# Retention on a hybrid encoder layer: values centred and held stationary, group norm and gate with features on partitions

## The edit

The value projection is centred in place, head by head, once for all tokens (`centre_values`, at piece 13), so that the product has mean zero over a head's features. The values become the stationary operand and the decayed scores the moving one: for a pair of heads, 8 matmuls of up to 512 columns, the two heads on the two halves of the output partitions. ScalarE squares the result out of PSUM; one matmul by a block matrix of 1/64 gives the variance, already spread over the features of each head; ScalarE adds the epsilon and takes the root, VectorE the reciprocal of all 512 columns, the product with the gate and the product with the result. The four transposes are gone. The gate's projection (group 6, two pieces) is made with features on partitions.

```diff
-            TOK = {2: vtok[:, 0, :, :], 5: vtok[:, 1, :, :], 6: cg[:], 9: vtok[:, 2, :, :]}
+            TOK = {2: vtok[:, 0, :, :], 5: vtok[:, 1, :, :], 9: vtok[:, 2, :, :]}
...
+                if g == 6:
+                    return cg[:, 2 * b + j, :], pz[j][:]
...
 # TensorE
-                    k, r = divmod(s - 4, 2)
+                    k, r = divmod(s - 3, 2)
                     if r == 0 and 0 <= k < KB:
-                        pe.wait_ge(c_y, k + 1)
-                        wait_over(pe, c_lo, k)
+                        pe.wait_ge(c_q, k + 1)
                         if k == 0:
+                            pe.wait_ge(c_ones, 4)
                             pe.wait_ge(b_lo, KB)
-                        y_turn(o_c, k).then_inc(c_tp, 1)
+                        else:
+                            pe.wait_ge(c_sq, k)
+                        nc.tensor.matmul(ps_y[:], over_head[:], sq_c[:], start=True, stop=True).then_inc(c_v, 1)
...
                         if k:
-                            pe.wait_ge(c_o, k)
+                            pe.wait_ge(c_y, k)
                         else:
+                            pe.wait_ge(c_mid, 1)
                             pe.wait_ge(b_o, KB)
-                        for e in range(2):
-                            for i in range(T):
-                                o = (e * T + i) * HD
-                                for j in range(i + 1):
-                                    p = C_OFF[j] + (i - j) * P
-                                    last = nc.tensor.matmul(ps_ob[:, o:o + HD], pd[e][:, p:p + P],
-                                                            vtok[:, CV, j, (2 * k + e) * HD:(2 * k + e + 1) * HD],
-                                                            start=(j == 0), stop=(j == i))
+                        for j in range(T):
+                            for e in range(2):
+                                p = C_OFF[j]
+                                last = nc.tensor.matmul(ps_ob[e * HD:(e + 1) * HD, j * P:N],
+                                                        vtok[:, CV, j, (2 * k + e) * HD:(2 * k + e + 1) * HD],
+                                                        pd[e][:, p:p + N - j * P], start=(j == 0), stop=(j == T - 1))
                         last.then_inc(c_pv, 1)
...
 # ScalarE
+                        act.wait_ge(c_pv, k + 1)
+                        wait_over(act, c_y, k)
+                        nc.scalar.activation(sq_c[:], ps_ob[:], ACT.Square).then_inc(c_q, 1)
...
-                        nc.scalar.activation(var[:, k, :], var[:, k, :], ACT.Sqrt).then_inc(c_sq, 1)
+                        nc.scalar.activation(sq_c[:], ps_y[:], ACT.Sqrt, bias=gn_eps[:]).then_inc(c_sq, 1)
...
 # VectorE
-                    do.after(nc.vector.tensor_reduce(m, o, AX_X, ALU.add))
-                    do.after(nc.vector.tensor_scalar(m, m, 1.0 / HD, None, ALU.mult))
-                    do.after(nc.vector.tensor_tensor(o, o, m.unsqueeze(2).to_broadcast(wide), ALU.subtract))
-                    do.after(nc.vector.tensor_tensor(sq_c[:], o, o, ALU.mult))
-                    do.after(nc.vector.tensor_reduce(v, sq_c[:], AX_X, ALU.add))
-                    nc.vector.tensor_scalar(v, v, 1.0 / HD, GN_EPS, ALU.mult, ALU.add).then_inc(c_v, 1)
+                def centre_values():
+                    dve.wait_ge(z_act, 12)
+                    v = vtok[:, CV, :, :].rearrange("p t (h d) -> p (t h) d", h=HEADS)
+                    do.after(nc.vector.tensor_reduce(mu[:], v, AX_X, ALU.add))
+                    do.after(nc.vector.tensor_scalar(mu[:], mu[:], 1.0 / HD, None, ALU.mult))
+                    nc.vector.tensor_tensor(v, v, mu[:].unsqueeze(2).to_broadcast([P, T * HEADS, HD]), ALU.subtract
+                                            ).then_inc(c_mid, 1)
...
                     dve.wait_ge(c_sq, k + 1)
-                    do.after(nc.vector.reciprocal(v, v))
-                    do.after(nc.vector.tensor_tensor(o, o, v.unsqueeze(2).to_broadcast([P, 2 * T, HD]), ALU.mult))
-                    nc.vector.scalar_tensor_tensor(o, o, 0.5, g, ALU.mult, ALU.mult).then_inc(c_y, 1)
+                    do.after(nc.vector.reciprocal(sq_c[:], sq_c[:]))
+                    do.after(nc.vector.tensor_tensor(sq_c[:], sq_c[:], tg[k % 2][:], ALU.mult))
+                    nc.vector.scalar_tensor_tensor(tg[k % 2][:], ps_ob[:], 0.5, sq_c[:], ALU.mult, ALU.mult
+                                                   ).then_inc(c_y, 1)
```

More of the change, by code:

```diff
@@ L251, in trunk @@
         top = nc.sbuf_usable_end // 32 * 32
-        cg = nc.alloc_sbuf_tensor_at("cg", [P, T, BW], F32, offset=top - T * BW * 4)
+        cg = nc.alloc_sbuf_tensor_at("cg", [P, KB, N], F32, offset=top - T * BW * 4)
         mem_sb = nc.alloc_sbuf_tensor_at("mem_sb", [P, MEM // P, D], F32, offset=top - T * BW * 4)
@@ L293, in trunk @@
             pd = [nc.alloc_sbuf_tensor_at(f"c_p{i}", [P, 10 * P], F32, offset=x_at + 5120 * i) for i in range(2)]
-            o_c = [nc.alloc_sbuf_tensor_at(f"c_o{i}", [P, T, P], F32, offset=x_at + 2048 * (5 + i)) for i in range(2)]
-            sq_c = nc.alloc_sbuf_tensor_at("c_sq", [P, 2 * T, HD], F32, offset=x_at + 2048 * 7)
+            sq_c = nc.alloc_sbuf_tensor_at("c_sq", [P, N], F32, offset=x_at + 2048 * 7)
             p_d = [[nc.alloc_sbuf_tensor_at(f"d_p{i}{m}", [P, N], F32, offset=x_at + 2048 * (2 * i + m))
@@ L327, in trunk @@
             nmax_b, rsum_b = (sbuf(c, "b_" + n, [P, U_B]) for n in ("nmax", "rsum"))
-            mu, var = (sbuf(c, "c_" + n, [P, KB, 2 * T]) for n in ("mu", "var"))
+            mu = sbuf(c, "c_mu", [P, T * HEADS])
+            over_head, gn_eps = sbuf(c, "c_over", [P, P]), sbuf(c, "c_eps", [P, 1])
             nmax_d, rsum_d = (sbuf(c, "d_" + n, [P, 2, U_D]) for n in ("nmax", "rsum"))
@@ L349, in trunk @@
             c_in = [sem(f"c_in{i}") for i in range(4)]
-            c_s, c_p, c_pv, c_o, c_v, c_sq, c_th, c_y, c_tp, c_hi, c_lo = (
-                sem("c_" + n) for n in ("s", "p", "pv", "o", "var", "sqrt", "tanh", "y", "tp", "yhi", "ylo"))
+            c_s, c_p, c_pv, c_q, c_v, c_sq, c_th, c_y, c_hi, c_lo, c_mid, c_ones = (
+                sem("c_" + n) for n in ("s", "p", "pv", "squares", "var", "sqrt", "tanh", "y", "yhi", "ylo", "mid",
+                                        "ones"))
             d_in, d_s, d_min, d_exp, d_at, d_t, d_pT, d_pv, d_o, d_v, d_sq, d_y, d_tp, d_hi, d_lo, d_lam, d_le = (
@@ L445, in load_decay @@
                     pool.dma_start(decay[h % 4][:], a["decay"][:, h, :]).then_inc(c_in[h % 4], 16)
+                nc.gpsimd.memset(over_head[:], 0.0).then_inc(c_ones, 1)
+                for e in range(2):
+                    pool.wait_ge(c_ones, e + 1)
+                    nc.gpsimd.memset(over_head[e * HD:(e + 1) * HD, e * HD:(e + 1) * HD], 1.0 / HD).then_inc(c_ones, 1)
+                pool.wait_ge(c_ones, 3)
+                nc.gpsimd.memset(gn_eps[:], GN_EPS).then_inc(c_ones, 1)
                 pool.wait_ge(x1_tp, KD)
@@ L637, in step_d @@
                             pe.wait_ge(z_act, MIX_PIECES - 4)
-                            pe.wait_ge(c_o, KB)
+                            pe.wait_ge(c_y, KB)
                         if t == 0:
@@ L844, in step_c @@
                 def step_c(s):
+                    k, r = divmod(s - 4, 2)
+                    if r == 0 and 0 <= k < KB:
+                        act.wait_ge(c_y, k + 1)
+                        nc.scalar.copy(zR[:, CQ0 + k, :], tg[k % 2][:]).then_inc(c_hi, 1)
                     k, r = divmod(s, 2)
@@ L848, in step_c @@
                             act.wait_ge(z_dve, MIX_PIECES - 10)
[L849 to L852, removed]
+                        wait_over(act, c_lo, k - 1)
+                        nc.scalar.activation(tg[k % 2][:], cg[:, k, :], ACT.Tanh, scale=0.5).then_inc(c_th, 1)
+                    k, r = divmod(s - 2, 2)
                     if r == 0 and 0 <= k < KB:
-                        y_hi(c_tp, c_hi, CQ0, k)
+                        act.wait_ge(c_pv, k + 1)
+                        wait_over(act, c_y, k)
+                        nc.scalar.activation(sq_c[:], ps_ob[:], ACT.Square).then_inc(c_q, 1)
                     k, r = divmod(s - 3, 2)
@@ L1093, in step_b @@
                         y_lo(b_hi, b_lo, BQ0, k)
[L1095 to L1098, removed]
-                    do.after(nc.vector.tensor_reduce(m, o, AX_X, ALU.add))
-                    do.after(nc.vector.tensor_scalar(m, m, 1.0 / HD, None, ALU.mult))
-                    do.after(nc.vector.tensor_tensor(o, o, m.unsqueeze(2).to_broadcast(wide), ALU.subtract))
-                    do.after(nc.vector.tensor_tensor(sq_c[:], o, o, ALU.mult))
-                    do.after(nc.vector.tensor_reduce(v, sq_c[:], AX_X, ALU.add))
-                    nc.vector.tensor_scalar(v, v, 1.0 / HD, GN_EPS, ALU.mult, ALU.add).then_inc(c_v, 1)
+                def centre_values():
[5 more added lines that the diff above has]
+                                            ).then_inc(c_mid, 1)
```

(21 more changed lines are left out.)

## The computation

```python
inner = jnp.einsum("bcihd,bcjhd->bchij", q, k) * decay[None, None]
o_inner = jnp.einsum("bchij,bcjhe->bcihe", inner, v)
...
o = o_inner + o_cross
mu = jnp.mean(o, axis=-1, keepdims=True)
var = jnp.mean(jnp.square(o - mu), axis=-1, keepdims=True)
o = ((o - mu) * lax.rsqrt(var + GN_EPS)).reshape(b, n, RET_HEADS * RET_VD)
return (jax.nn.silu(g.astype(f32)) * o).astype(g.dtype)
```

## Where the time went without the edit

| | us |
|---|---|
| median of 3 runs | 1422.15 (1420.71 to 1425.05) |
| the profiled execution, its own time | 1423.21 |
| its span | 1421.6 |
| TensorE matmul busy (PE) | 1225.6 (86%) |
| VectorE busy (DVE) | 528.0 (37%) |
| ScalarE busy (ACT) | 387.5 (27%) |
| granted TensorE clock, mean | 0.963 |

### Profiler output for the unedited kernel

One profiled execution on the slowest core, in us unless ns is written; L12 is line 12 of the kernel. 1 busy time (PEld: TensorE's weight loads), 2 busy tenths in 40 slices (PEclk: granted clock), 3 DMA queues, 4 the chain that ended last, 5 costly groups with the idle time before them and its releaser, 6 DMA issues. The chain is left out here.

```text
span 1421.6 us, 15483 instructions
## 1 busy us (share of the span) xinstructions
PE 1225.6 (86%) x6254; PEld 829.3 (58%) x6254; DVE 528.0 (37%) x951; ACT 387.5 (27%) x638; POOL 95.2 (7%) x121
## 2 busy tenths in 40 slices
PE   6999999999999988999998864997877859977782
PEld 5887997897687766888886542333332213333230
DVE  4333444667857387345364534110010001010004
ACT  5222232235433332243253221121111102111112
POOL 1000000000000000000000003111111011111100
PEclk9999999999999999999999986999999988999996
DMA  7322213112123212423322059999999999999994
GB/s 263 116 80 84 75 60 108 71 60 83 45 68 111 88 64 77 165 89 104 118 90 85 5 221 355 335 407 412 410 415 413 418 414 369 406 414 413 411 384 184
DMA packets 50600, 301.66 MB, mean 212 GB/s; under 512 B 8984, under 2 KB 9384, under 8 KB 20450
## 3 DMA queue, kind: packets, MB, share of 16 engines
q1 hardware_dynamic: 41778, 281.06, 51.2%
q0 software_dynamic: 8224, 17.52, 3.8%
q10 hardware_dynamic: 528, 2.10, 0.4%
HBM read 296.77 MB, written 12.93 MB: 218 GB/s over the span
## 5 line engine op out<-in xcount | busy, mean ns | idle before, releaser
L1770 PE MATMUL e_u<-w_raw,xT 128*64 128x512 f32 x1056 | 241.3, 602 | 60.3 <-DMA w_raw<-in_w 56.9
L1770 PEld LDWEIGHTS e_u<-w_raw,xT 128*64 128x64 f32 x1056 | 80.6, 138 | 215.7 <-issue 211.6
L2063 DVE SCALAR_TENSOR_TENSOR tn<-tn,e_u 64x512 f32<-64x512 f32 x32 | 21.7, 679 | 419.4 <-ACT tn L1994 419.4
L286 DVE TENSOR_TENSOR s_lo<-s_raw,s_hi 128x2048 fp32r<-128x2048 f32 (+1 forms) x68 | 138.5, 2037 | 42.7 <-ACT s_hi L281 41.8
L281 ACT CAST s_hi<-s_raw 128x2048 fp32r<-128x2048 f32 (+1 forms) x68 | 115.8, 1703 | 104.5 <-PE pz L529 34.7
L1780 PE MATMUL e_y<-w_raw,hidT 128*64 128x512 f32 x528 | 124.5, 615 | 15.5 <-ACT hidT L1989 15.0
L513 PE MATMUL pz<-hT_hi,s_hi 128*128 128x512 f32 x256 | 103.6, 405 | 11.7 <-DVE s_lo L286 11.7
L1984 ACT COPY xT<-e_x 128x512 f32<-128x512 f32 x32 | 18.8, 586 | 318.4 <-PE e_x L1755 318.4
L497 PE MATMUL pz<-hT_hi,s_hi 128*128 128x512 f32 x256 | 102.8, 402 | 0.0
L513 PE MATMUL pz<-hT_lo,s_hi 128*128 128x512 f32 x256 | 100.9, 394 | 0.0
L513 PE MATMUL pz<-hT_hi,s_lo 128*128 128x512 f32 x256 | 100.9, 394 | 0.0
(11 more groups left out here) (355 smaller groups left out, 1914.7 us busy)
## 6 DMA issues: line engine op xcount, KB each, us to landing
w_raw<-in_w SPq DMA_DIRECT2D x198, 1024.0 KB, 27.1
s_raw<-in_w_mix SPq DMA_DIRECT2D x30, 1024.0 KB
s_raw<-in_w_gb SPq DMA_DIRECT2D x32, 768.0 KB
s_raw<-in_w_out_pieces SPq DMA_DIRECT2D x4, 1024.0 KB
w_raw<-ys_scratch SPq DMA_DIRECT2D x8, 512.0 KB, 7.8
x_sb<-in_x SPq DMA_DIRECT2D x4, 512.0 KB, 4.6
rel_bias<-in_rel_tiles POOLq DMA_DIRECT2D x8, 256.0 KB, 3.0
decay<-in_decay POOLq DMA_DIRECT2D x8, 256.0 KB, 4.6
```

The costliest lines, as they stand in the source:

```text
L286: nc.vector.tensor_tensor(w_lo[n % 2][:, 0:w], w_raw[n % 2][:, 0:w], w_hi[n % 2][:, 0:w].bitcast(F32), ALU.subtract).then_inc(w_split, 1)
L1770: m = nc.tensor.matmul(ps_u[o][lo:lo + FIRST, :], xT[b][:, k * FIRST:(k + 1) * FIRST], raw[j][:, kk * FF:(kk + 1) * FF], start=k == 0, sto ...
L2063: nc.vector.scalar_tensor_tensor(tn[:], tn[:], 1.0, ps_u[b][0:FIRST, :], ALU.add, ALU.mult).then_inc(s_hm, 1)
```

## Expected

The prediction took TensorE to be the limit where retention runs. Savings of 8.9, 1.9 and 1.0 us against 3.6 us added gave -8.2 us, hence 1414.0 us, range 1410.5 to 1419.0.

## Timing with the edit

The edit hardly moved the run time (-0.21%).

| | before | changed |
|---|---|---|
| median of 22 runs each | 1422.41 us (1418.33 to 1425.90) | 1418.98 us (1415.09 to 1421.92) |
| ratio | | 0.9979, 95% interval 0.9971 to 0.9988 |
| first projection matmul (L497, after: L506) to the merge stage (first L513, after: L522) | 392.1 - 18.6 = 373.5 us | 386.7 - 17.8 = 368.9 us |

The account below looks back on a forecast made before the run.

Parts of the forecast that it names:

- the sum of the costs: TensorE's work in the retention: savings of 8.9, 1.9 and 1.0 us against 3.6 us added, -8.2 us in all.
- TensorE is the limit where the change acts: Retention, 250 to 260 us: TensorE busy for all 10.00 us at full clock, VectorE for 5.29.
- The costs of TensorE's work: Retention: value products save 8.9 us, sixteen transposes 1.9, the gate's two pieces 1.0; four variance products add 3.6.
- The pace that I took from the experts' first product: For the new value products: 0.228 us a record, 0.91 us per 512 columns of both heads, 9.1 for all.
- I expect no wait, or parts of a microsecond: Retention: TensorE reaches the next value product some 9 us behind the variance product, the chain taking 7 to 8 us.
- the chain behind the variance product: Retention's finish of a pair of heads: root, reciprocal, two products, with table load, estimated at 7 to 8 us.
- Time there should reach the end one for one: Stages behind the retention start when TensorE is through, so its time there should pass fully into the kernel's time.

## Looking back

### Why the prediction was right in its work and wrong in its size

**The main cause.** TensorE's work fell by about 8 us, as forecast, but the kernel gained only 3.0 us (1.7 to 4.1), mainly because VectorE's new finish of a pair of heads (reciprocal and two products) makes TensorE wait twice. Two new waits of 0.6 and 2.4 us appeared, and with the reciprocal over 512 columns left out both went and the merge stage, which follows the mixers, began 3.3 us earlier: 7.9 us earlier than in the kernel before, against 4.6 with the reciprocal in (all starts counted from the first projection matmul). A reciprocal takes 3.35 us where the product over the same columns takes 0.69. Of the 5.2 us that are missing from the forecast, this cause accounts for 3.3 and the sum of the costs for 0.3; the other 1.6 us lie behind the start of the merge stage and are not explained, but for 0.3 outside the span (see what stays open).

**TensorE is the limit where the change acts: right as far as the third pair of heads.** In the kernel before it was busy for every us from 250 to 280, and with only the diagonal value products left there, 10.7 us less of TensorE's work, the merge stage began 10.5 us earlier. In the changed kernel the fourth pair already waits 0.6 us, and at the seam to the differential attention (310 to 320 us), the mixer that follows, VectorE was busy for 9.65 us and TensorE for 7.62.

**The costs of TensorE's work: right.** I had said 8.9 us less for the value products, 1.9 for the transposes, 1.0 for the gate's projection, 3.6 more for the variance, 8.2 us in all. From the start of a pair's value products to the mixer's next matmul (scores, or after the change the variance product for the first three) the traces have 10.13, 10.15, 10.41 and 7.43 us before and 7.88, 7.88, 8.15 and 5.37 after: 8.8 us less. The transposes took 2.0 us (0.52, 0.53, 0.43 and 0.53), the gate's pieces gave 1.1, the variance products cost 3.8. The sum is 8.1 us, and without the reciprocal the merge stage began 7.9 us earlier. The pace that I took from the experts' first product (0.228 us a record in two column halves) carried over. The Trainium skill, in "TensorEngine Tiling (Array Packing)", section "When to Use Tiling", advises just this exchange: with 64 columns on the moving side, swap the operands and use two column tiles. The trace agrees: a pair's value products took 4.68 us before and 2.37 after.

**"I expect no wait, or parts of a microsecond": wrong, the step that failed.** The waits came to 3.0 us and cost 3.3. I gave the chain behind the variance product 7 to 8 us and TensorE some 9 us until the next value product. The first chain took 8.3 us (255.65 to the end of the product at 263.92), and TensorE came to the second pair's product at 264.82: 0.9 us to spare. That the estimate of the chain came near was partly luck: the table load that it counts stood ahead of the variance product (250.81 us), off the chain, and 1.7 us of other work of VectorE, which it doesn't count, stood between root and reciprocal. For the fourth pair no score products of 1.77 us stand ahead of the value product any more, so TensorE came sooner; it may not overwrite the result before the finish has read it, where in the kernel before a copy right behind the product freed it, and it waited 0.6 us. I had not looked beyond the retention at all. There the last finish stands ahead of the differential attention's minima over 256 columns in VectorE's order, and TensorE waited 2.4 us for these. In the kernel before, 3.9 us of the work on a pair's result (copy, centring, squares, sums) ran straight behind the value product, and only 1.6 us after the root. Now all 4.7 us come behind the variance product and the root, in one block. The total is smaller, but it comes later and all at once.

**It is not merely the order.** With that block moved behind the minima that TensorE waited for, the 2.4 us wait went, but later steps waited (0.98 us for one copy of VectorE) or lasted longer, and the merge stage began only 0.4 to 0.5 us earlier. Other places for the block were not tried.

**"Time there should reach the end one for one": right for a later start, not shown to the microsecond for an earlier one.** With the old value products run twice the merge stage began 18.0 us later and the time was 19.6 us longer (17.5 to 21.9). With starts 10.5 and 7.9 us earlier (only diagonal products; no reciprocal) the stages up to the store of the experts' rows took no longer than otherwise, 454.6 and 456.1 us; behind the rows the experts' work differed there, and their times say nothing.

**What stays open.** The merge stage starts 4.6 us earlier, the time is 3.0 us shorter, and 2.4 us when both kernels were measured again (1.0 to 4.0). 0.3 us of the difference lie outside the span: the time exceeds the span by 1.97 us on average in the changed kernel and by 1.64 in the kernel before, and by 1.96 in both variants of the changed kernel. That leaves 4.3 us to be expected, just above both intervals (which end at 4.1 and 4.0), and 1.3 us unexplained, 1.9 in the second measurement. The stages behind the start vary by 2.2 to 2.8 us from trace to trace in either kernel, so six traces neither show nor exclude it. In the runs of one group the granted clock averaged 0.9607 in the changed kernel and 0.9632 in the kernel before, but in another group the kernel before had 0.9619 and 0.9625, and the variant with the finish moved had the lowest clock, 0.9592, with a shorter time. So the clock is not shown to be the cause.

**The range.** It was 1410.5 to 1419.0 us around 1414.0, and the median of 1418.98 lies 0.02 us inside its edge, but 5.0 us off its centre. It was centred on a sum without waits, although the slack was estimated at a microsecond or two.

### What to carry to other kernels

Where an engine is full, count its saved work from starts and from a form that the trace already has; that was good to 0.3 us here. Then walk its program on into the stage behind, and ask at each point what it needs from the other engines, which now have less time for it. A statistic that a matmul spreads over all columns before its reciprocal saved the transposes here, but made the reciprocal run over all of them (3.35 us for 512 columns against 0.20 for 8), and put the whole finish behind that matmul and the root. An experiment that alters the output of a layer ahead of a router tells nothing through the total time; its trace up to the router still does.

### What the runs showed of the hardware that I had not expected

- The column-wise reciprocal: 3.35 us for 128x512, 0.19 to 0.20 us for 128x8, so about 6.3 ns for each further element, where a product over 512 takes 0.69 us in all. The Trainium skill, in "VectorE: DVE Perf Modes", section "First, the fixed hardware budget", says that the reciprocal is an iterative divide with a repeat count of 8. No run here shows the repeats; that a reciprocal takes 4.9 times as long as a product at 512 columns goes with them.
- The merge stage's length took one of two values: from its first gate projection to its last it was 284.4 or 284.5 us in three traces and 282.7 to 282.8 in five, and the kernel before and the changed one each had both.
- The time beyond the span differed by kernel and was steady in it: 1.96 to 1.97 us on average with the changed code, 1.62 to 1.64 with the code before, and single runs stayed within 0.06 us of that.
